# A gated delta-rule scan with its transfers, substitution and key products in another order

**Trace summary.** The page is one execution under the profiler, slowest core; times in us unless marked ns, Lnnn a source line. Parts: engine busy times, 40 slices in busy tenths (PEclk is TensorE's granted clock), DMA queues, the critical chain, the costliest instruction groups (busy, mean ns, idle before and its releaser), DMA issues. The chain is left out here.

```text
span 2968.2 us, 46123 instructions
## 1 busy us (share of the span) xinstructions
PE 2691.4 (91%) x18134; PEld 2530.2 (85%) x18134; DVE 1406.6 (47%) x2321; ACT 1040.6 (35%) x1801; POOL 601.8 (20%) x488
## 2 busy tenths in 40 slices
PE   7999999899899999728999868989999999999999
PEld 3898999788788888726777758889999999999999
DVE  4564332156667676447888833352222242222222
ACT  4212333234234343136778733332222222222211
POOL 1001222334333433133223221210111000111100
PEclk9999999989779899858999989999999999999999
DMA  5324664343343332140000044332222233222232
GB/s 202 144 80 131 220 220 158 125 117 95 90 138 86 97 101 72 58 164 14 9 17 16 12 180 167 116 98 71 78 76 72 78 114 94 71 78 71 69 96 70
DMA packets 195643, 294.22 MB, mean 99 GB/s; under 512 B 82800, under 2 KB 121744, under 8 KB 193936
## 3 DMA queue, kind: packets, MB, share of 16 engines
q1 hardware_dynamic: 192592, 276.15, 29.9%
q10 hardware_dynamic: 2880, 15.73, 1.5%
HBM read 228.28 MB, written 63.52 MB: 98 GB/s over the span
## 5 line engine op out<-in xcount | busy, mean ns | idle before, releaser
L277 PE MATMUL f_ps<-mf_h_hi,mf_w_hi 128*128 128x320 f32 x1408 | 435.1, 309 | 1.4 <-PEq L1985 1.4
L277 PE MATMUL f_ps<-mf_h_hi,mf_w_lo 128*128 128x320 f32 x1408 | 435.1, 309 | 0.0
L277 PE MATMUL f_ps<-mf_h_lo,mf_w_hi 128*128 128x320 f32 x1408 | 435.1, 309 | 0.0
L2418 DVE TENSOR_TENSOR mf_w_lo<-mf_w_raw,mf_w_hi 128x1024 fp32r<-128x1024 f32 (+1 forms) x135 | 188.9, 1399 | 431.7 <-ACT mf_w_hi L2270 431.4
L277 PE MATMUL proj_ps<-h_hi,w_hi 128*128 128x320 f32 x896 | 282.9, 316 | 6.0 <-DVE w_lo L571 5.6
L277 PE MATMUL proj_ps<-h_lo,w_hi 128*128 128x320 f32 x896 | 278.2, 311 | 0.0
L277 PE MATMUL proj_ps<-h_hi,w_lo 128*128 128x320 f32 x896 | 278.1, 310 | 0.0
L277 PEld LDWEIGHTS f_ps<-mf_h_hi,mf_w_hi 128*128 128x128 f32 x1408 | 264.4, 188 | 1.6 <-issue 1.6
L277 PEld LDWEIGHTS f_ps<-mf_h_lo,mf_w_hi 128*128 128x128 f32 x1408 | 264.4, 188 | 0.0
L277 PEld LDWEIGHTS f_ps<-mf_h_hi,mf_w_lo 128*128 128x128 f32 x1408 | 264.4, 188 | 0.0
L2344 POOL TENSOR_TENSOR f_ff_lo<-f_ff_f,f_ff_hi 128x640 f32 (+1 forms) x44 | 69.3, 1575 | 783.4 <-ACT f_ff_hi L2270 783.4
(11 more groups left out here) (321 smaller groups left out, 6434.2 us busy)
## 6 DMA issues: line engine op xcount, KB each, us to landing
mf_w_raw<-w_up_dram SPq DMA_DIRECT2D x88, 512.0 KB, 3.5
w_raw<-w_in_dram SPq DMA_DIRECT2D x48, 512.0 KB, 4.3
w_ada_raw<-w_ada_dram SPq DMA_DIRECT2D x16, 1024.0 KB, 5.0
mf_w_raw<-w_mix_dram SPq DMA_DIRECT2D x32, 512.0 KB, 4.8
mf_w_raw<-w_down_dram SPq DMA_DIRECT2D x32, 448.0 KB, 3.3
delta_t<-delta_tile ACTq DMA_DIRECT2D x10, 1024.0 KB, 6.7
decay_t<-g_rows SPq DMA_DIRECT2D x40, 256.0 KB, 4.5
kq_t<-delta_t SPq DMA_DIRECT2D x20, 512.0 KB, 4.5
```

Source lines behind the costliest of these rows:

```text
L277: ins = nc.tensor.matmul(out, w(k), a(k), start=(first and n == 0 and q == 0), stop=(last and n == len(ks) - 1 and q == 2))
L2418: nc.vector.tensor_tensor(wlo[:, slot, 0:nk], raw[:, slot, 0:nk], whi[:, slot, 0:nk].bitcast(F32), ALU.subtract).then_inc(E[half]["lo"], 1)
```

**Timings so far.**

| what | value |
|---|---|
| median of 3 runs | 2975.38 us |
| the profiled execution, its own time | 2969.94 us |
| its span in the profile | 2968.2 us |
| TensorE matmul busy | 2691.4 us (91%) |
| VectorE busy | 1406.6 us (47%) |
| ScalarE busy | 1040.6 us (35%) |
| GpSimd busy | 601.8 us (20%) |
| mean granted TensorE clock | 0.945 |

**Computes.**

```python
lmat = jnp.where(tril_strict, jnp.einsum('bnhid,bnhjd->bnhij', k_beta, k) * decay, 0.0)
t_inv = lax.linalg.triangular_solve(eye + lmat, jnp.broadcast_to(eye, lmat.shape),
                                    left_side=True, lower=True, unit_diagonal=True)
a_intra = jnp.where(tril_incl, jnp.einsum('bnhid,bnhjd->bnhij', q, k) * decay, 0.0)
def step(state, xs):
    q_i, k_i, u_i, w_i, g_i, a_i = xs
    v_new = u_i - jnp.einsum('bhcd,bhde->bhce', w_i, state)
    o_i = (jnp.einsum('bhcd,bhde->bhce', q_i * jnp.exp(g_i)[..., None], state)
           + jnp.einsum('bhij,bhje->bhie', a_i, v_new))
    g_last = g_i[..., -1]
    state = (state * jnp.exp(g_last)[..., None, None]
             + jnp.einsum('bhcd,bhce->bhde', k_i * jnp.exp(g_last[..., None] - g_i)[..., None], v_new))
    return state, o_i
```

**Change tried.** The key products of a unit run in the first half of levels 5 and 6, in place of the second half. On VectorE they stand ahead of the substitution, whose rows are now spread over three levels. The pair of inverses is copied by ScalarE after level 6, in place of level 5, and is stored by two transfers in place of one; eight transfers bring it into `XB`, in place of sixteen. The blocks are sent out by ScalarE's queue in level 6. In the opening, odd halves of the projection's first tiles use a second bank.

```diff
--- before.py
+++ after.py
@@ -795,7 +795,7 @@
         block = ctx.enter_context(nc.Block())
 
         LV = list(range(4, LEVELS))
-        K_AT = {(LV[1], 1): 0, (LV[2], 1): 1}
+        K_AT = {(LV[1], 0): 0, (LV[2], 0): 1}
         REC_AT = {LV[0]: 0, LV[1]: 1, LV[2]: 2}
         UNITS = range(-3, NU + 1)
         has = lambda u: 0 <= u < NU
@@ -829,7 +829,7 @@
 
 
         SLOTS = 3 * len(LV) + 4
-        BASE_ROWS = ((1, 2, 3, 4, 5), (6, 7), (8,), (9,))
+        BASE_AT = {LV[0]: (1, 2, 3, 4, 5), LV[1]: (6, 7, 8), LV[2]: (9,)}
         STEP_AT = {1: 0, 6: 9, 8: 13, 9: 15}
         BASE = 17
         HALF = [(m, hf) for hf in range(2) for m in range(FILL_TILES)]
@@ -854,6 +854,8 @@
                     at[0] += n
         assert at[0] == PER * NF
         started = lambda u, s: [t for t, g, lo, hi in pieces[u, s] if g == 0 and lo == 0]
+        OPENING = 12
+        fill_bank = lambda t, g: (BC[1][:, 1] if 2 * t + g < OPENING and g else FB)[:, 0:GN]
         ended = lambda u, s: [(t, g) for t, g, lo, hi in pieces[u, s] if hi == 3 * KT]
 
         @block.sync
@@ -873,28 +875,23 @@
                     src = io["g_rows"][u % 2, tile(u), 4 * c:4 * c + 4].rearrange("h n -> (h n)").partition_broadcast(P)
                     sp.dma_start(DT[:, u % 2, c].rearrange("p h i -> p (h i)"), src).then_inc(grow_in[u % 2][c], 16)
 
-            def blocks_out(k):
-                sp.wait_ge(e["a_out"], a_index["k", k, 1, 1] + 1)
-                for b in range(8):
-                    rows = slice(16 * b, 16 * b + 16)
-                    sp.dma_start(io["diag"][b].rearrange("h j i -> j h i"), NTf[rows, k % 4].rearrange("p c h i -> p (c h) i")[:, :, rows]).then_inc(e["blocks_out"], 16)
-
             def blocks_in(k):
                 sp.wait_ge(e["blocks_out"], 128 * (k + 1))
                 sp.dma_start(dg[:], io["diag"].rearrange("b h j i -> (b h) (j i)")).then_inc(e["blocks_in"], 16)
 
             def inverse_out(k):
                 sp.wait_ge(e["xo_ready"], 2 * k + 2)
-                sp.dma_start(io["diag_inv"].rearrange("b h t j i -> (b h) (t j i)"), xo[:].rearrange("p t n -> p (t n)").bitcast(F32)).then_inc(e["pair_out"], 16)
+                for x in range(2):
+                    dst = io["diag_inv"][:, x].rearrange("b h i j -> b h (i j)")
+                    sp.dma_start(dst, xo[:, x].bitcast(F32)).then_inc(e["pair_out"], 16)
 
             def inverse_in(k):
-                sp.wait_ge(e["pair_out"], 16 * (k + 1))
+                sp.wait_ge(e["pair_out"], 32 * (k + 1))
                 if k:
                     sp.wait_ge(e["z_ps"], z_index[k - 1, LV[0], 1] + 1)
                 for b in range(8):
                     rows = slice(16 * b, 16 * b + 16)
-                    for x in range(2):
-                        sp.dma_start(XB[rows, x, :, rows].bitcast(F32), io["diag_inv"][b, :, x].rearrange("h i j -> i h j")).then_inc(e["xb_in"], 16)
+                    sp.dma_start(XB[rows].rearrange("p x h i -> p (x h) i")[:, :, rows].bitcast(F32), io["diag_inv"][b].rearrange("x h i j -> i (x h) j")).then_inc(e["xb_in"], 16)
 
             def store(u):
                 sp.wait_ge(e["o_ready"], u + 1)
@@ -950,11 +947,6 @@
                     load_kv(u + 1)
                 for s in range(3, 6):
                     fill(u, s)
-                if has(u + 1):
-                    inverse_out(u + 1)
-                    if u == -1:
-                        sp.wait_ge(e["xb_zero"], 1)
-                    inverse_in(u + 1)
                 reload(u, 1)
                 if u == 4:
                     sp.wait_ge(e["s_ready"], 4)
@@ -967,8 +959,11 @@
                     if has(u - 1):
                         sp.wait_ge(e["qs_ps"], u)
                     load_kq(u + 3)
-                if has(u + 2):
-                    blocks_out(u + 2)
+                if has(u + 1):
+                    inverse_out(u + 1)
+                    if u == -1:
+                        sp.wait_ge(e["xb_zero"], 1)
+                    inverse_in(u + 1)
                 reload(u, 2)
                 if has(u - 1):
                     store(u - 1)
@@ -1048,7 +1043,7 @@
                     act.wait_ge(e["fill_ps"], 2 * t + g + 1)
                     if g == 0 and t >= 2:
                         act.wait_ge(f_stored[t % 2], 16 * (t // 2))
-                    nc.scalar.activation(fout[:, t % 2, g], FB[:, 0:GN], ACT.Copy).then_inc(e["fill_out"], 1)
+                    nc.scalar.activation(fout[:, t % 2, g], fill_bank(t, g), ACT.Copy).then_inc(e["fill_out"], 1)
 
             def decay(u, c):
                 act.wait_ge(grow_in[u % 2][c], 16 * (u // 2 + 1))
@@ -1058,10 +1053,16 @@
                 act.wait_ge(e["relu_ready"], 4 * (2 * u + c + 1))
                 nc.scalar.activation(DT[:, u % 2, c], DT[:, u % 2, c], ACT.Exp, scale=-1.0).then_inc(e["exp_ready"], 1)
 
+            def blocks_out(k):
+                act.wait_ge(e["a_out"], a_index["k", k, 1, 1] + 1)
+                for b in range(8):
+                    rows = slice(16 * b, 16 * b + 16)
+                    act.dma_start(io["diag"][b].rearrange("h j i -> j h i"), NTf[rows, k % 4].rearrange("p c h i -> p (c h) i")[:, :, rows]).then_inc(e["blocks_out"], 16)
+
             def inverse_pair(k):
                 act.wait_ge(e["base_step"], BASE * (k + 1))
                 if k:
-                    act.wait_ge(e["pair_out"], 16 * k)
+                    act.wait_ge(e["pair_out"], 32 * k)
                 as_is = xc[:]
                 turned = xc[:].rearrange("p (i j) -> p j i", i=16)
                 for x in range(2):
@@ -1075,7 +1076,9 @@
                             act.wait_ge(e["z_ps"], z_index[u, lv, c] + 1)
                             nc.scalar.activation(XX[:, c].rearrange("p t h i -> p t (h i)"), BC[c][:], ACT.Copy).then_inc(e["x_ready"], 1)
                         fill(u, 3 * i + 1 + c)
-                    if has(u + 1) and lv == LV[1]:
+                    if has(u + 2) and lv == LV[2]:
+                        blocks_out(u + 2)
+                    if has(u + 1) and lv == LV[2]:
                         inverse_pair(u + 1)
                     if has(u + 3) and lv in (LV[1], LV[2]):
                         decay(u + 3, lv - LV[1])
@@ -1174,14 +1177,12 @@
                             nc.vector.tensor_tensor(Y[:, c], bank(a), idn(keep["levels"][:, lv - LV[0], u % 2]), ALU.mult).then_inc(e["a_out"], 1)
                     if has(u - 1):
                         recur(u - 1, REC_AT[lv])
-                    if has(u + 1) and i < 2:
-                        diagonal(u + 1, BASE_ROWS[2 * i])
-                        diagonal(u + 1, BASE_ROWS[2 * i + 1])
-                    fill(u, 3 * i)
-                    for c in range(2):
-                        if has(u + 2) and (lv, c) in K_AT:
-                            products(u + 2, K_AT[lv, c])
-                        fill(u, 3 * i + 1 + c)
+                    if has(u + 2) and (lv, 0) in K_AT:
+                        products(u + 2, K_AT[lv, 0])
+                    if has(u + 1):
+                        diagonal(u + 1, BASE_AT[lv])
+                    for s in range(3 * i, 3 * i + 3):
+                        fill(u, s)
                 for c in range(2):
                     if has(u):
                         a = a_index["r", u, c]
@@ -1223,13 +1224,14 @@
                             pe.wait_ge(e["fill_lo"], t)
                         if t == FILL_TILES:
                             pe.wait_ge(e["h2_in"], 128)
-                    if lo == 0 and 2 * t + g:
-                        pe.wait_ge(e["fill_out"], 2 * t + g)
+                    n = 2 * t + g
+                    if lo == 0 and n > 1:
+                        pe.wait_ge(e["fill_out"], n if n >= OPENING else n - 1)
                     for i in range(lo, hi):
                         k, part = divmod(i, 3)
                         w = flo if part == 2 else fhi
                         h = h_lo if part == 1 else h_hi
-                        last = mm(FB[:, 0:GN], w[:, t % 2, k], h[:, k, g * GN:(g + 1) * GN], i == 0, i == 3 * KT - 1)
+                        last = mm(fill_bank(t, g), w[:, t % 2, k], h[:, k, g * GN:(g + 1) * GN], i == 0, i == 3 * KT - 1)
                     if hi == 3 * KT:
                         last.then_inc(e["fill_ps"], 1)
 
@@ -1283,7 +1285,7 @@
                             a = a_index["y", u, lv, c]
                             a_bank_free(a)
                             if lv == LV[0]:
-                                pe.wait_ge(e["xb_in"], 256 * (u + 1))
+                                pe.wait_ge(e["xb_in"], 128 * (u + 1))
                                 pe.wait_ge(e["ni_ready"], 2 * u + c + 1)
                             else:
                                 pe.wait_ge(e["x_ready"], z_index[u, lv - 1, c] + 1)
@@ -1299,6 +1301,8 @@
                             if lv == LV[0]:
                                 if has(u - 1):
                                     pe.wait_ge(e["w_ready"], 2 * u + c - 1)
```

(4 more changed lines are left out.)

**Estimate beforehand.** The prediction took TensorE's nearly full static order of work to bound the scan, as long as x_base arrives in time. About +3.6 us on 19 units, 68 us, less 6 in the opening, gave about 60 us slower: 3035 us, range 2985 to 3090.

**Outcome.** The kernel now needs 3.5% more time.

The changed kernel takes 3077.99 us, the median of 4 runs (3071.27 to 3088.78), against 2975.97 us: a ratio of 1.0346, 95% interval 1.0304 to 1.0388. It is 102 us slower. The prediction was 3035 us, with a range of 2985 to 3090.

A forecast was written before the change was run, and what follows sets the result against it.

The forecast's parts named there:

- The chain from the last eviction to x_base: Scan, each unit: eight issues, pair copy, way out, eight transfers back and landing take about 13 us after the eviction.
- The forecast wait, 33 less 27.4: Scan: x_base comes 33 us after a unit's start; TensorE, relieved of its waits, wants it at 27.4.
- stays near 20.0: Last level: the second x_inv eviction, ended 20.4 us into the unit before, stays near 20.0 us.
- a unit gets some 3.6 us longer, 68 us over 19 units: Scan: late x_base adds about 3.6 us to each of 19 units, 68 us.
- a low clock only as something that hides the chain: Scan: where the granted clock is low, TensorE's own tail is longer and hides more of the chain; no size given.
- Some 1.7 us won in each unit: Scan: key products ahead of a level's second half, substitution after them, remove about 1.4 + 0.3 us of waits.
- Six microseconds won in the opening: Opening: the second bank saves up to 10.2 us of waiting for fill_stage, say 6.
- the way to the other side: Scan: short issues and early pair bring x_base in time; 1.7 us on 19 units, 6 in opening, 2937 us; faster 0.14.

**Why the prediction was right, and where its sum was too small.**

The main cause of the 102 us is that x_base, the input of each unit's first products, comes too late. The change copies the pair of inverses one level later on ScalarE, behind eight transfer issues. TensorE then waits 96.8 us in 19 units, 5.1 us each on average, and runs the head of 18 of these units at the low clock. In the kernel before with only the pair one level later, the same wait (96.1 us) appears and the time is 3094.0 us against 2974.2.

**The chain from the last eviction to x_base, forecast at about 13 us from the eviction's end.** Right: in the unit whose first products start at 969.60 us, it takes 11.8 us from that end, and 12.6 on average. From the eviction's start, 1.0 us earlier, it is 12.8 and 13.6 us; ScalarE's issues began there, and not behind the eviction. The forecast wait, 33 less 27.4, was 5.6 us; 5.1 were measured.

**The last eviction "stays near 20.0" us into the unit, so that a unit gets some 3.6 us longer, 68 us over 19 units.** This is the step that was too small: a unit got 5.94 us longer, 113 us, in two profiled executions 119 us apart (the medians are 102 apart). On average the last eviction ends 24.6 us into a unit, against 22.3 before: 2.3 us later, where 0.4 earlier was forecast. From it to the next unit's start, the unit grew by 3.7 us (13.6 against 9.95 from the eviction's start), which is the part that the sum held. The sum's terms give 4.0 us rather than 3.6 (33.0 less 29.0), and they rest on one unit of 29.0 us where the mean is 31.25; that 3.6 and 3.7 agree so closely is partly luck.

The 2.3 us are what the wait does to the work behind it. The prediction spoke of a low clock only as something that hides the chain. The first x_inv eviction already starts 5.66 us into a unit, against 3.37 before, and from the first to the last eviction a unit takes 17.9 us in both kernels. So the whole of it arises at the head of a unit. In the first 3 us of the products on x_base the granted clock is at its low level in 18 of the 19 units (the other one stands behind the shortest wait, 1.1 us), and in the kernel before in one of them. These 2.3 us in 19 units are 44 us, nearly all of what the sum lacked. The matmuls on x_base there take 415 ns in the median against 274, and the stretch of the 19 units has 268 us at 1.2 GHz against 125. With 30 matmuls more in each unit's wait, whose results nobody reads, two units of 19 began at the low clock, the first eviction came at 3.66 us, the matmuls took 275 ns, 106 us in all were at the low clock, and the kernel fell from 3078.0 to 3044.2 us although it did more work. So the idle wait brought the low clock at the head. The Trainium skill, "TensorE: Matmul & The Clock Gate", section "HAM oscillation — how this bites in real kernels", describes such a loop, in which each DMA wait throttles TensorE and the next round starts at half rate; the trace agrees, with 1.94 us for eight products behind a wait and 1.00 us without one.

**Some 1.7 us won in each unit by key products ahead of the second half.** The wait for attn_t, 27.3 us, did go, but the stretch between the evictions did not get shorter (17.9 us). With the pair copied early again, the blocks back on SyncE's queue and the new order of the key products kept, the waits for VectorE's masked result (y_res) were 42.5 us against 20.0, and the 19 units took 608.6 us against 593.8. The order moved the wait more than it removed it. Of the 14.8 us, 9.8 stand in one unit, with a wait of 5.5 us for the last transfer of the projection's late input, 0.5 before. Ten of the y_res waits, 12.5 us, come 17 to 20 us into a unit, where the kernel before has none. That the rows 8 and 9 of the substitution, which then stand between the key products and y_res, make them is likely by VectorE's order, and was not tried alone.

**Six microseconds won in the opening.** Unit 0 started 5.5 us later, at 626.1 us against 620.6. With pair and blocks put back it started at 613.9, 6.6 us earlier: the gain is real, and the late pair and ScalarE's issues took it back. Alone on the kernel before, the late pair starts unit 0 at 628.2 us and the issues start it at 630.8.

**"ScalarE's issues are so short that x_base arrives in time", the way to the other side.** It did not happen. Eight issues take 3.69 us on ScalarE. With the pair ahead of them the kernel took 3038.1 us, so in this chain they are about 40 us of the loss.

**What the prediction did not see.** ScalarE's queue is a second, separate cause. With only the sending of the blocks moved to ScalarE, the kernel before got 2.7% slower: 3053.4 us against 2973.5. The decay step stands behind the issues, so GpSimd's chain for a unit ends 9.1 us into it (mean of 19 units) and not 5.3, right where VectorE does the small steps of the substitution. Of the small products, 61 of 114 took over 0.6 us, against 1 of 114 before, and of the first copies 16 of 19, against 9. In the changed kernel this does not show: TensorE waits so long for x_base that GpSimd is done 3.6 us into the unit, the substitution starts at 5.1, and none of 114 products and none of 19 copies is held up. It came out when the pair was put back alone: 3026.8 us, and 58 of 114 held up. The two causes overlap and do not add up. Alone they cost 4.1% and 2.7%, together with the rest of the change 3.5%, and with both taken out 0.2% is left (2979.8 us against 2973.5).

**What to carry to other kernels.**

A wait of some microseconds on TensorE can cost more than its length: add the work behind it at the low clock, here 2.3 us behind each 5.1 us. Count from the mean unit and not from one that happens to be short. Before putting issues on an engine's queue because it is idle two thirds of the time, look at what stands behind them in its order, and at which engine that feeds. When undoing one part of a change gives back only half of the loss, look for a cause that the first one was hiding, and try it alone on the kernel before.

**What was not expected of the hardware.**

- VectorE's small operations are held up by GpSimd's, and not all kinds of them. In the changed kernel with the old orders of key products and substitution and the pair's old place, but with the blocks sent by ScalarE, the copy of 2 elements took 1031 ns on average against 154 in the changed kernel, the product of 18 elements 707 against 173, and the sum behind it 164 against 164. The rows of that kernel, then of the changed one (line, shapes, count | busy us, mean ns | idle before):

```profile
L1160 DVE COPY diag_inverse<-diag_blocks 64x2 f32<-64x2 f32 x19 | 19.6, 1031 | 4.1 <-DMA diag_blocks<-diag 4.1
L1162 DVE TENSOR_TENSOR diag_products<-diag_blocks,diag_inverse 64x18 f32<-64x18 f32 x19 | 13.4, 707 | 0.7
L1163 DVE TENSOR_REDUCE diag_inverse<-diag_products 64x6 f32<-64x18 f32 x19 | 3.1, 164 | 0.7
```

```profile
L1160 DVE COPY diag_inverse<-diag_blocks 64x2 f32<-64x2 f32 x19 | 2.9, 154 | 1.4 <-DMA diag_blocks<-diag 1.4
L1162 DVE TENSOR_TENSOR diag_products<-diag_blocks,diag_inverse 64x18 f32<-64x18 f32 x19 | 3.3, 173 | 0.7
L1163 DVE TENSOR_REDUCE diag_inverse<-diag_products 64x6 f32<-64x18 f32 x19 | 3.1, 164 | 0.7
```

  The Trainium skill, "SBUF — State Buffer", section "Who interferes with whom", has VectorE and GpSimd share a pair of ports, as an exclusive lock: a copy, or an operation with two SBUF inputs, can contend with a GpSimd instruction that reads SBUF, and on trn2 a reduction never does. These rows agree in all three.
- The length of a matmul's record is not its price. One matmul of 320 columns is shown with 0.31 us at the high clock, but 14 in a row, put into TensorE's wait, took 2.22 us, 0.16 us each, as the records overlap. In the projection's pieces, where each has other weights, the records are as long and the starts as close (926.71 and 926.86 us in the changed kernel).
- Issues on ScalarE's queue began 0.04 us after the start of an eviction that lasts 1.03 us (956.80 and 956.76). They run beside the engine's own work, but the activation behind them waits for all eight: it starts at 960.59, and the last issue ends at 960.49.
